# Stacked banks summed by VectorE in one reading, gates on one-hot rows by ScalarE alone, and two orders

**Trace summary.** The page is one execution under the profiler, slowest core; times in us unless marked ns, Lnnn a source line. Parts: engine busy times, 40 slices in busy tenths (PEclk is TensorE's granted clock), DMA queues, the critical chain, the costliest instruction groups (busy, mean ns, idle before and its releaser), DMA issues.

```text
span 3285.8 us, 41366 instructions
## 1 busy us (share of the span) xinstructions
PE 3262.7 (99%) x17580; PEld 2808.4 (85%) x17580; DVE 2109.8 (64%) x2189; ACT 1498.6 (46%) x1724; POOL 43.1 (1%) x48
## 2 busy tenths in 40 slices
PE   8999999999999999999999999999999999999999
PEld 7888988898888888888888887888898888888887
DVE  7776799976655555565666655567675666546654
ACT  6764457664333434343443445544444433333432
POOL 1000000000000000000000001000000000000000
PEclk9999999999999999999999999999999999999999
DMA  6445446686555555555566555444555555555554
GB/s 225 154 141 180 166 170 203 194 266 233 189 215 189 214 183 200 211 189 216 191 219 230 192 181 176 155 148 155 191 190 195 180 183 188 205 192 181 191 192 167
DMA packets 119367, 627.73 MB, mean 191 GB/s; under 512 B 10000, under 2 KB 43536, under 8 KB 46992
## 3 DMA queue, kind: packets, MB, share of 16 engines
q1 hardware_dynamic: 119184, 625.08, 53.8%
HBM read 606.16 MB, written 18.87 MB: 190 GB/s over the span
## 4 chain that ended last, share of the span: by engine, by line
PE 93%; DVE 5%; ACT 1%; issue 1%; DMA 0%; POOL 0%; SPq 0%; ACTq 0%; DVEq 0%
PE bank L577 28%; PE bank L518 15%; PE bank L519 15%; PE bank L520 15%; PE bank L578 14%; DVE w_lo L1686 1%; PE bank L824 1%; PE bank L585 1%; DVE hot L2141 1%; PE bank L708 1%; ACT w_hi L1049 1%; PE bank L652 0%; ACT hot L1353 0%; DMA x<-in_x 0%; PE bank L620 0%
## 5 line engine op out<-in xcount | busy, mean ns | idle before, releaser
L1686 DVE TENSOR_TENSOR w_lo<-w_raw,w_hi 128x2048 fp32r<-128x2048 f32 (+1 forms) x552 | 1263.1, 2288 | 887.5 <-ACT w_hi L1049 887.3
L577 PE MATMUL bank<-h,w_hi 128*128 128x512 f32 x4224 | 1490.0, 397 | 1.7 <-DVE w_lo L1686 1.5
L1049 ACT ACTIVATE w_hi<-w_raw 128x2048 fp32r<-128x2048 f32 (+1 forms) x552 | 1054.5, 1910 | 883.2 <-PE bank L520 556.0
L578 PE MATMUL bank<-h,w_lo 128*128 128x256 f32 x4224 | 1183.5, 280 | 0.0
L577 PEld LDWEIGHTS bank<-h,w_hi 128*128 128x128 f32 x4224 | 792.5, 188 | 189.2 <-DVE w_lo L1686 1.5
L578 PEld LDWEIGHTS bank<-h,w_lo 128*128 128x128 f32 x4224 | 797.7, 189 | 0.5
L520 PE MATMUL bank<-w_hi,hid_lo 128*128 128x512 f32 x1376 | 535.3, 389 | 0.0
L518 PE MATMUL bank<-w_hi,hid_e 128*128 128x512 f32 x896 | 349.0, 389 | 0.2 <-DVE hid_lo L2194 0.2
L519 PE MATMUL bank<-w_lo,hid_e 128*128 128x512 f32 x896 | 348.6, 389 | 0.0
L520 PEld LDWEIGHTS bank<-w_hi,hid_lo 128*128 128x128 f32 x1376 | 258.3, 188 | 53.8
L518 PEld LDWEIGHTS bank<-w_hi,hid_e 128*128 128x128 f32 x896 | 168.2, 188 | 35.5 <-issue 0.6
(11 more groups left out here) (316 smaller groups left out, 3245.1 us busy)
## 6 DMA issues: line engine op xcount, KB each, us to landing
w_raw<-in_u_cols SPq DMA_DIRECT2D x128, 1024.0 KB, 4.8
w_raw<-in_v_rows SPq DMA_DIRECT2D x128, 1024.0 KB, 4.8
w_raw<-in_w_gu SPq DMA_DIRECT2D x88, 1024.0 KB, 4.8
w_raw<-in_w_down SPq DMA_DIRECT2D x44, 1024.0 KB, 4.8
w_raw<-in_w_gate SPq DMA_DIRECT2D x40, 1024.0 KB, 4.8
w_raw<-in_w_dil SPq DMA_DIRECT2D x24, 1024.0 KB, 4.8
w_raw<-in_w_out SPq DMA_DIRECT2D x16, 1024.0 KB, 4.8
w_raw<-in_w_pq SPq DMA_DIRECT2D x16, 1024.0 KB, 4.9
```

The source lines that it names most:

```text
L577: e.matmul(psum[g.bank[n]][:], hi[:, cut:cut + P], both, start=t == 0, stop=False)
L578: last = e.matmul(psum[g.bank[n]][:, 0:S], lo[:, cut:cut + P], a[:, t, 0, :], start=False, stop=t == g.tiles - 1)
L1049: e.activation(w_hi[i % N_SPLIT][:, 0:n], w_raw[i % N_RAW][:, 0:n], ACT.Copy).then_inc(w_hi_in, 1)
L1686: e.tensor_tensor(w_lo[s][:, 0:n], w_raw[i % N_RAW][:, 0:n], w_hi[s][:, 0:n].bitcast(F32), ALU.subtract).then_inc(w_lo_in, 1)
```

**Old kernel.**

| what | value |
|---|---|
| time, median of 3 runs | 3293.11 us (3291.49 to 3293.22) |
| profiled execution, its own time | 3287.59 us |
| its span | 3285.8 us |
| TensorE matmul, busy | 3262.7 us (99%) |
| VectorE, busy | 2109.8 us (64%) |
| ScalarE, busy | 1498.6 us (46%) |
| chain that ended last | TensorE 93%, VectorE 5%, ScalarE 1%, issue 1% |

**Reference program.**

```python
# block 1: windowed attention beside a gated linear recurrence
y_lru = gelu(x_gate) * h_rec                       # "rec" and "gate" are products of the input
x = x + concat(rms_norm(y_attn), rms_norm(y_lru)) @ w_out
# block 1: PEER, 8 heads, the top 16 of 128 x 128 experts each
act = gelu(einsum('cd,ced->ce', xc, u_emb[ic]))
out = einsum('ce,ced->cd', gates * act, v_emb[ic])
# block 2: latent attention beside dilated attention, gates, a gated MLP
q_rope = apply_rope(rms_norm(q_rope, g_q_rope), cos, sin)
x = x + (g0 * y_a + g1 * y_b) @ w_o
x = x + (silu(gt) * up) @ w_down
```

**Patch.** Every stacked bank is now summed by VectorE in one reduction; ScalarE's copies of half banks, their semaphore and the waits that stood before them go, and three of those waits move to VectorE. All eights of first one-hot rows are gated by ScalarE. And two orders: in "out1" VectorE computes the means of the recurrent output before it makes the low half of a chunk ahead, instead of after; and in the queries' rotated heads (b = 1) two low halves are no longer made between the steps of the norm but with the next chunk of the loop.

```diff
-WHOLE = {"g0", "ya", "g1", "gu0", "gu1", *(f"u{p}" for p in range(3, PARTS))}
-HALF = {}
...
-GATED_BY_VECTOR = [i >= EIGHTS // 2 and i % 2 == 1 for i in range(EIGHTS)]
+GATED_BY_VECTOR = [False] * EIGHTS
...
 scalar_program
-            def half_of(dst, name, n):
-                e.wait_ge(mm, GEMMS[name].filled[n])
-                return e.activation(dst, bank_of(name, n)[:, S:2 * S], ACT.Copy)
...
-                if n >= 2:
-                    e.wait_ge(conv, n - 1)
-                half_of(rec_sum[n % 2][:], "rec", n).then_inc(half_in, 1)
...
                 if n == 4:
-                    e.wait_ge(lru_ratio, 4)
-                half_of(gate_c[:, n, :], "gate", n).then_inc(half_in, 1)
-                if n == 4:
                     gelu(0)
...
-                    if p == 1 and n == 0:
-                        e.wait_ge(picked_in, 1)
-                    if p == 1 and n == 12:
-                        e.wait_ge(hot_mm, EIGHTS - 2)
-                    if p == 2 and n == 0:
-                        e.wait_ge(turn_in, 2)
-                    if p == 2 and n == 8:
-                        e.wait_ge(hot_mm, 2 * EIGHTS)
-                    if f"u{p}" not in WHOLE:
-                        half_of(acts[p % 3][:, n, :], f"u{p}", n).then_inc(half_in, 1)
...
 vector_program
             def sum_of_halves(dst, name, n):
-                if name in WHOLE:
-                    e.wait_ge(mm, GEMMS[name].filled[n])
-                    return e.tensor_reduce(dst, bank_of(name, n)[:].rearrange("p (a s) -> p s a", a=2), AX.X, ALU.add)
-                e.wait_ge(half_in, HALF[name, n])
-                return e.tensor_tensor(dst, bank_of(name, n)[:, 0:S], dst, ALU.add)
+                e.wait_ge(mm, GEMMS[name].filled[n])
+                return e.tensor_reduce(dst, bank_of(name, n)[:].rearrange("p (a s) -> p s a", a=2), AX.X, ALU.add)
...
             for i, j in enumerate(OUT_ORDER):
+                if i == 2:
+                    e.wait_ge(ysum_mm, 1)
+                    for b in range(NB):
+                        mean_of(rs_cols[b][0], psum[7][:, b:b + 1], LW).then_inc(rs_mean, 1)
                 ahead("out1", j)
...
-                if i == 2:
-                    e.wait_ge(ysum_mm, 1)
-                    for b in range(NB):
-                        mean_of(rs_cols[b][0], psum[7][:, b:b + 1], LW).then_inc(rs_mean, 1)
                 side.step()
...
+                    if (p, n) == (1, 12):
+                        e.wait_ge(hot_mm, EIGHTS - 2)
+                    if (p, n) == (2, 8):
+                        e.wait_ge(hot_mm, 2 * EIGHTS)
+                    if (p, n) == (2, 0):
+                        e.wait_ge(turn_in, 2)
                     act = acts[p % 3][:, n, :]
                     sum_of_halves(act, f"u{p}", n).then_inc(u_sum, 1)
...
-            def head_norm(name, n, b, heads, width, dst, eps=EPS, gain=None, with_mean=True, amid=None):
+            def head_norm(name, n, b, heads, width, dst, eps=EPS, gain=None, with_mean=True):
...
-                if amid is not None:
-                    amid()
...
-                        last = GEMMS["uq"].chunk[j] + N_SPLIT
-                        head_norm("uq", j, b, 8, ROPE, qr_rows[:, b, :, :], gain="g_q_rope_2",
-                                  amid=(lambda: split_to(last + 1)) if b else None)
+                        head_norm("uq", j, b, 8, ROPE, qr_rows[:, b, :, :], gain="g_q_rope_2")
...
                         if b == 0:
-                            split_to(last)
+                            split_to(GEMMS["uq"].chunk[j] + N_SPLIT)
```

More of the change, by code:

```diff
@@ L259, in build @@
         raw_in, w_hi_in, w_lo_in, mm = sems("raw_in", N_RAW), sem("w_hi_in"), sem("w_lo_in"), sem("mm")
-        half_in = sem("half_in")
         x_in, gain_in, first_in, const_in = sems("x_in", 4), sem("gain_in"), sem("first_in"), sem("const_in")
```

**Predicted.** The prediction took TensorE, busy 99% of the span, to bound the kernel. Its losses summed as 3.5 + 1 + 3 + 0.5 = 8 us, so 3293 + 8 = 3301 us, between 3293 and 3309.

**After the run.** Change in run time: -0.18%.

The changed kernel took 3282.47 us (median of 10 runs, 3281.02 to 3287.95) beside 3291.15 us for the kernel before on the same chip (10 runs): a ratio of 0.9982, 95% interval 0.9974 to 0.9991, so 5.9 us less (3.0 to 8.6). The profiled execution had a span of 3280.9 us beside 3285.8. It is a small gain, made of larger parts with opposite signs.

What follows compares the result with a forecast made beforehand.

Steps and rivals of the forecast that it cites:

- the third term: Means in out1 before a low half, two low halves moved behind the queries' rotation: together 0.5 us of loss.
- The first term: First two expert parts: VectorE's longer whole-bank sums add 4.9 us of work, some 3.5 us reaching TensorE as late low halves.
- The recurrent and gate products: Recurrent tiles at the start, where VectorE also leads: the whole-bank sums add about 1 us.
- The second term: Gate-building steps, 640 to 713 us: ScalarE gates a second eight rows per step, 0.4 us each, 3 us of loss.
- The strongest way to no loss: VectorE's 12.5 us of dropped waits pay for longer readings and ScalarE's gates fit under TensorE's products: 3294 us.

**Why the prediction was wrong.**

Forecast were 3301 us, 8 us slower; measured were 3282.5, 5.9 us faster.

**The main cause, and the step that failed: the third term, the two orders, priced at 0.5 us of loss together.** They are the gain, not a loss. With them alone the kernel took 14.1 us less (ratio 0.9957, 0.9941 to 0.9974; in its trace the two places gave back 10.6 us); with all but them, 5.3 us more (1.0016, 1.0006 to 1.0026). The 0.5 us rested on no row of either place, though the page before counted 23 us without TensorE at work, and 7.2 of them lay here: 3.0 us of waiting for the means in out1, 4.2 us for the queries' norm. A low half (VectorE's part in preparing a chunk of weights) looked like needed work that had only changed places. But in the norm VectorE first waited 3.72 us for the high half of that chunk and then worked 2.29 us, all while the program held the bank that TensorE needed; with this low half (one, not the two of the forecast) behind it, the norm ended without that delay, and TensorE waited for no weights there.

**What was not in the sum at all: the clock.** Before, the granted clock behind the two waits was 0.77 and 0.59 in stretches of 7 us, so partly at 1.2 GHz, and behind the second wait products of 512 columns started 0.43 us apart in place of 0.23. With 18 products that add to no result put into the second wait, and nothing else changed, the clock stayed full and the kernel was 3.3 us faster (ratio 0.9990, 0.9981 to 0.9999). Setting the n-th product of TensorE in the trace after against the n-th before, that place gave back 7.0 us: 4.3 of idling and 2.7 of slow products. The Trainium skill, "TensorE: Matmul & The Clock Gate", section "Part 1: The HAM clock gate", says that the array's clock is at half when it has idled and at full when it is busy; the trace agrees, with full clock where the second wait was filled or gone, and half for a time behind the waits of 3.0 and 4.2 us. That TensorE's idling brings the half clock is shown at the norm by the filled wait; in out1 it is inferred.

**The first term, whole sums in u0 and u1 (the first two expert parts): right in kind, 3.5 us for a measured 4.4.** VectorE had 4.6 us without work in 130, and 18 readings of 0.27 us more each asked for 4.9. The path was not the one I named. TensorE did not wait longer for low halves (0.3 us, before and after); VectorE's one-hot rows came later, ScalarE waited for them (8.7 us, before 4.1) to gate them, and TensorE's one-hot products waited for the gated rows, 1.1 us before and 4.3 after. With ScalarE's half copies back in u0 and u1 alone the wait was 0.8 us and the kernel took 3277.7 us, a ratio of 0.9963 to the kernel before.

**The recurrent and gate products, 1 us forecast: 0.8 us** in the profiled execution (TensorE 1.1 us later at their end, 0.3 of it there at the first product). This is not clear of chance. Four other executions with the old sums were between 0.0 and 2.2 us earlier at this point than the one of the kernel before, and two others with the new sums 0.3 us earlier and 1.5 us later: a loss is likely, its size is not settled.

**The second term, the gates: 3 us forecast, 1.3 us traced** from the end of u1 to the end of the one-hot products, with the sums of u2 (the third part) in it; no run parts the two. I had set ScalarE's work from 640 to 713 us at 73.1 us in 73.0; it was busy 69.2, so it had a little room left.

**The strongest way to no loss that I named**, VectorE's waits for ScalarE's copies paying for the longer readings, did not happen in u0 and u1, where 4.4 us were lost all the same. That ScalarE has 64 copies less did help in out1: with the sums and gates changed and both orders put back, the wait for the means was 1.4 us in place of 3.0, the clock stayed full, and that place gave back 3.7 us. The order alone gave back 3.9 us there, both together 4.7. So of the 4.7 us the order's own share is small in the changed kernel, some 1 us in these executions; the norm is where the order alone decides. These sizes are not sharp: the half clock behind a wait differed between executions (0.59 over 7 us at the norm in one, 0.76 in another, which cost 1.6 us less there with the wait still 3.9 us).

The sum by the matched products, in the profiled executions: 0.3 at the start, + 0.8, - 4.7, + 4.4, + 1.3, - 7.0 = - 4.9 us, the difference of the spans (3280.9 and 3285.8).

**What to carry to other kernels.**

A kernel whose main engine is busy 99% of the time still has its few waits, and an order that touches one of them can be worth more than all the work moved between engines that run beside, as here. Before pricing a changed order, look at that place in the list of TensorE's waits, and ask which buffer the moved work was holding back; where the clock falls behind a wait, count a wait of some microseconds once for itself and once for the slow products behind it. On an engine that has no room in a stage, a longer instruction cost nearly its full length here (4.4 us of some 4.9), but it may show at a consumer two engines further on.

**What the hardware showed that was not expected.**

The stage of the first gate and up products ran at one of two paces, at full clock in both, though the program is the same there in all these kernels. TensorE from 2600 to 2700 us (the count of products stands in the first brackets), in the kernel before and then with the two orders alone:

```profile
2600.00:2700.00 100.00, 100.00 (x578) 88.17 (x578) 62.52 (x63) 39.52 (x36) 0.00 (x0) 1.00 0.52 184
```

```profile
2600.00:2700.00 100.00, 100.00 (x568) 86.83 (x567) 62.01 (x64) 40.03 (x36) 0.00 (x0) 1.00 0.53 186
```

578 products or 568 in 100 us, 4.9 us over the stage. The profiled executions with one or both orders alone, with half copies put back in u0 and u1, and with 18 filling products had the slow pace; those of the kernel before, of the changed kernel, with 36 filling products, and with sums and gates alone had the quick one. So offsets at the end of a trace hold this too. TensorE's busy time is 100.00 us in both; of its figures only the counts and the time of the weight loads differ. The Trainium skill, "Perfetto Trace Analysis", section "Identifying the Most-Contended Engine", says that matmul busy time is no good measure of how close TensorE is to its peak, and names the busy time of its weight loads as one of two to use instead; the trace agrees, 88.17 beside 86.83 where the matmul busy time shows no difference. What sets the pace stays open. One execution of each kernel was traced, so that the pace goes by the execution and not by the kernel is not shown. The times speak for it: of 15 runs of the kernel before on one chip seven lie between 3284.91 and 3287.68 us and seven between 3291.01 and 3292.63, their means 5.1 us apart, about what the two paces differ by. The profiled executions with the slow pace were the longest of their kernel's runs in three cases (3280.38 us with the two orders alone, beside 3275.31 to 3277.62 for the others) and third of ten in the fourth. No run tested it.
